# The state space part spread between the units of the input projection, with one matmul group per state group and one Toeplitz kernel

### Which function is being tuned?

```python
z = rms_norm(x, g_norm) @ p['w_in']
oa, shift_new, s_new = rwkv7_mix(z[..., :A_COLS], shift_prev, s_rwkv, p)
ob, hr, hi = s5_mix(z[..., A_COLS:], h_re, h_im, p)   # 32 groups of 16 channels, 64 complex states each
y = x + jnp.concatenate([oa, ob], axis=-1) @ p['w_out']
...
    lam_bar = jnp.exp(lam_dt)
    b_bar = ((lam_bar - 1.0) / lam)[..., None] * b
    bu = jnp.einsum('gpc,btgc->btgp', b_bar, uf.reshape(bsz, t, N_GROUPS, GROUP_CH))
    _, h = lax.associative_scan(combine, (cnt, bu), axis=1)
...
    y = jnp.real(jnp.einsum('gcp,btgp->btgc', c, h)).reshape(bsz, t, D_B) + p['d'].astype(f32) * uf
    y = jax.nn.gelu(y)
    y = y * jax.nn.sigmoid(y @ p['w_glu'].astype(f32))
```

### Which lines change?

The S5 rounds are issued between halves of units 4 to 17 of the projection (`S5_AT`, `beside`), and on VectorE and ScalarE between the evacuations. Each group gets its own product with a dense operand of 64 rows instead of half of a block-diagonal one. Only the Toeplitz kernel's first block row is computed; it is stored to DRAM and eight loads per round put its shifted copies into a 128x128 tile per group (`toeplitz`). The relayouts of inputs and of outputs go through DRAM too. The skip term `d` is added into the kernel's first block, so `s5_sum` goes. The samples' states move from GpSimd to VectorE. GELU reads PSUM directly. The new tiles lie in the space of `X`, which is loaded again afterwards. Weight columns are put in another order on the host. The queue that brings the weights (SP) now holds the Toeplitz transfers between weight loads.

```diff
+        UC = XF[:, 0:2560].rearrange("p (a g c) -> p a g c", a=4, g=8)
+        CL = XF[:, 2560:3712].rearrange("p (i j t c) -> p i j t c", i=2, j=4, t=L5 + 1)
+        TOE = XF[:, 3712:4736].rearrange("p (g c) -> p g c", g=8)
...
+        UD, YD = [nc.dram_tensor(n, (4, P, T), F32, kind="Internal").ap() for n in ("u_rows", "y_rows")]
+        GD = nc.dram_tensor("g_rows", (4, P, P), F32, kind="Internal").ap()
...
+            def toeplitz(j5):
+
+                sp.wait_ge(gs5_evac, j5 + 1)
+                sp.dma_start(GD[j5], GS5).then_inc(gd_out, 16)
+                sp.wait_ge(gd_out, 16 * (j5 + 1))
+                if j5 > 0:
+                    sp.wait_ge(y5_done, j5)
+                rows = GD[j5].rearrange("(g c) x -> c g x", c=16)
+                for n in range(L5):
+                    sp.dma_start(TOE[16 * (7 - n):16 * (8 - n), :, 16 * n:P], rows[:, :, 0:P - 16 * n]).then_inc(toe_in, 16)
+
+            for n in range(2, 7):
+                load_in(n)
+            toeplitz(0)
+            load_in(7)
+            load_in(8)
+            toeplitz(1)
+            load_in(9)
+            toeplitz(2)
             sp.wait_ge(w_split, 2 * N_IN)
             sp.dma_start(WG, wglu).then_inc(glu_w_in, 16)
-
+            toeplitz(3)
...
+                sp.dma_start(YD[a], UC[:, a].rearrange("p g c -> p (g c)")).then_inc(yd_out, 16)
+                sp.wait_ge(yd_out, 16 * (a + 1))
+            for a in range(4):
+                rows = YD[a].rearrange("(t c) (g n) -> g c t n", c=16, g=8)
+                for g in range(8):
+                    sp.dma_start(UF[16 * g:16 * g + 16, a], rows[g]).then_inc(y_relayout[a], 16)
+            for k in range(KT):
+                sp.dma_start(X[:, k], xT[:, k]).then_inc(x_in[k], 16)
...
-            for j5 in range(4):
-                s5_samples(j5)
...
+            def s5_transposes(j5):
 
                 pe.wait_ge(m1t_ready, j5 + 1)
...
+                if j5 > 0:
+                    pe.wait_ge(gs5_evac, j5)
+                    pe.wait_ge(xs_evac, 2 * j5)
                 for ri in range(2):
                     for j in range(4):
-                        for t2 in range(2):
-                            last = mm(PS[:, 4 + ri, j * NC5:(j + 1) * NC5], M1[:, ri, t2, j],
-                                      UR[:, j, j5, t2 * NC5:(t2 + 1) * NC5], start=(t2 == 0), stop=(t2 == 1))
+                        last = tr(PS[:, 4 + ri, j * P:(j + 1) * P], M1T[:, ri, j], IDN)
+                    last.then_inc(m1_transposed, 1)
+
+            def s5_ends(j5):
+
+                pe.wait_ge(u_relayout[j5], 16 * L5)
+                pe.wait_ge(m1_ready, 2 * j5 + 2)
+                for ri in range(2):
+                    for j in range(4):
+                        for g in range(2):
+                            q = slice(64 * g, 64 * g + 64)
+                            last = mm(PS[q, 4 + ri, j * NC5:(j + 1) * NC5], M1[:, ri, j, q], UC[:, j5, 4 * g + j],
+                                      start=True, stop=True)
                     last.then_inc(xs_done, 1)
 
-            def s5_toeplitz(j5):
-                CL = CL2[:, j5 % 2]
+            def s5_kernel(j5):
+
                 pe.wait_ge(cl_ready, j5 + 1)
-                if j5 > 0:
-                    pe.wait_ge(y5_sum, j5)
+                pe.wait_ge(bbp_ready, j5 + 1)
+                pe.wait_ge(xs_evac, 2 * j5 + 1)
                 for j in range(4):
                     for ri in range(2):
-                        mm(PS[:, 6, j * P:(j + 1) * P], M1T[:, ri, j, 4:8, :].rearrange("p a b -> p (a b)"),
-                           CL[:, ri, j, 1:5, :].rearrange("p a b -> p (a b)"), start=(ri == 0), stop=(ri == 1))
-                    for s in range(4):
+                        last = mm(PS[32 * j:32 * j + 32, 4, 0:P], BBP[:, ri, j],
+                                  CL[:, ri, j, 0:L5].rearrange("p t c -> p (t c)"), start=(ri == 0), stop=(ri == 1))
+                last.then_inc(g5_done, 1)
+
+            def s5_y(j5):
+
+                pe.wait_ge(toe_in, 16 * L5 * (j5 + 1))
+                pe.wait_ge(hs_ready, j5 + 1)
+                if j5 > 0:
+                    pe.wait_ge(g_out, j5)
+                for j in range(4):
+                    for g in range(2):
+                        q, out = slice(64 * g, 64 * g + 64), PS[:, 6 + g, j * NC5:(j + 1) * NC5]
+                        mm(out, TOE[:, 2 * j + g], UC[:, j5, 4 * g + j], start=True, stop=False)
                         for ri in range(2):
-                            last = mm(PS[32 * s:32 * s + 32, 7, j * P + 32 * s:(j + 1) * P], M1T[:, ri, j, 7, :],
-                                      CL[:, ri, j, 0:4 - s, :].rearrange("p a b -> p (a b)"),
-                                      start=(ri == 0), stop=(ri == 1))
-                last.then_inc(toe_done, 1)
-
-            def s5_y(j5):
-                CL = CL2[:, j5 % 2]
-                pe.wait_ge(toe_ready, j5 + 1)
-                pe.wait_ge(hs_ready, 2 * (j5 + 1))
-                for j in range(4):
-                    at = (j % 2) * 2 * NC5
-                    mm(PS[:, 6 + j // 2, at:at + 2 * NC5], TOE[:, 1, j], UR[:, j, j5, :], start=True, stop=False)
-                    mm(PS[:, 6 + j // 2, at + NC5:at + 2 * NC5], TOE[:, 0, j], UR[:, j, j5, 0:NC5], start=False, stop=False)
-                    for t2 in range(2):
-                        for ri in range(2):
-                            last = mm(PS[:, 6 + j // 2, at + t2 * NC5:at + (t2 + 1) * NC5],
-                                      CL[:, ri, j, 1 + 4 * t2:5 + 4 * t2, :].rearrange("p a b -> p (a b)"),
-                                      HS[:, ri, j, :], start=False, stop=(t2 == 1 and ri == 1))
+                            last = mm(out, CL[q, ri, j, 1:1 + L5].rearrange("p t c -> p (t c)"), HS[q, ri, j],
+                                      start=False, stop=(ri == 1))
                 last.then_inc(y5_done, 1)
+
+            S5_AT = {(4, 1): (s5_transposes, 0), (5, 1): (s5_ends, 0), (7, 0): (s5_kernel, 0), (9, 0): (s5_y, 0),
+                     (9, 1): (s5_transposes, 1), (10, 0): (s5_ends, 1), (10, 1): (s5_kernel, 1), (12, 0): (s5_y, 1),
+                     (12, 1): (s5_transposes, 2), (13, 0): (s5_ends, 2), (13, 1): (s5_kernel, 2), (15, 0): (s5_y, 2),
+                     (15, 1): (s5_transposes, 3), (16, 0): (s5_ends, 3), (16, 1): (s5_kernel, 3), (17, 1): (s5_y, 3)}
+
+            def beside(i):
+
+                def part(n):
+                    at = (2 * i + (n - 1) // 48, (n - 1) // 24 % 2)
+                    if n % 24 == 0 and at in S5_AT:
+                        step, j5 = S5_AT[at]
+                        step(j5)
+                return part
...
-            def s5():
-                s5_front(0)
-                s5_toeplitz(0)
-                for j5 in range(4):
-                    s5_y(j5)
-                    if j5 + 1 < 4:
-                        s5_front(j5 + 1)
-                        s5_toeplitz(j5 + 1)
...
             for i in range(2, N_IN):
-                slot("in", i, i, XHB, XLB, KT)
-            s5()
+                slot("in", i, i, XHB, XLB, KT, 0, beside(i))
...
+            def u_out(a):
+
+                act.wait_ge(unit_evac, a + 3)
+                act.dma_start(UD[a], UF[:, a].rearrange("p t n -> p (t n)")).then_inc(ud_out, 16)
+                act.wait_ge(ud_out, 16 * (a + 1))
+
+            def u_in(a):
+
+                if a == 0:
+                    act.wait_ge(xn_lo, KT)
+                    act.wait_ge(sq_ready, KT)
+                rows = UD[a].rearrange("(g c) (t n) -> t c g n", c=16, t=L5)
+                for t in range(L5):
+                    act.dma_start(UC[16 * (7 - t):16 * (8 - t), a], rows[t]).then_inc(u_relayout[a], 16)
...
+            def s5_kernel(j5):
+
+                dve.wait_ge(g5_done, j5 + 1)
+                if j5 > 0:
+                    dve.wait_ge(gd_out, 16 * j5)
+                stt(GS5[:, 0:16], MASK16, prm_col("d5", j5), PS[:, 4, 0:16], M, A)
+                v.tensor_copy(GS5[:, 16:P], PS[:, 4, 16:P]).then_inc(gs5_evac, 1)
...
-            def s5():
-                dve.wait_ge(unit_done, 2 * N_IN)
-                o(v.memset(M1T[:, :, :, :, :], 0.0))
...
+            def in_stage(steps):
+
+                dve.wait_ge(xn_lo, KT)
+                v.memset(TOE[:, :, :], 0.0)
+                o(v.memset(BBP[:, :, :, :], 0.0))
+                next(steps)
+                next(steps)
+                rstd(0)
+                evac_in(0)
+                next(steps)
+                next(steps)
+                evac_in(1)
+                next(steps)
+                next(steps)
+                evac_in(2)
                 s5_powers(0)
+                evac_in(3)
                 s5_outs(0)
+                evac_in(4)
+                for _ in range(4):
+                    next(steps)
+                evac_in(5)
+                next(steps)
+                next(steps)
+                evac_in(6)
+                next(steps)
+                dve.wait_ge(ud_out, 32)
```

(171 more changed lines are left out.)

162 lines of the change are left out of this document (57 added, 105 removed).

### What does the profiler show before the change?

How to read it: one execution, slowest core, us unless ns; L and a number is a source line. 1 busy time by engine, 2 the same in 40 slices (tenths; PEclk the granted TensorE clock), 3 DMA queues, 4 the chain that set the end, 5 groups by cost and what they waited for, 6 DMA issues and landing times.

```text
span 1776.5 us, 33771 instructions
## 1 busy us (share of the span) xinstructions
PE 1633.4 (92%) x14616; PEld 1562.8 (88%) x14616; DVE 706.9 (40%) x1260; ACT 322.7 (18%) x632; POOL 580.1 (33%) x338
## 2 busy tenths in 40 slices
PE   6997776788887999999999999999899999999999
PEld 6996765676775999999999999987799999999999
DVE  6655766676755443300132112566443310033100
ACT  4001223221212122100011011255322200021000
POOL 2342243442302233333333333312133333333332
PEclk9997676899897999999999999998999999999999
DMA  7641001000002344444444445522244444444442
GB/s 298 172 142 38 6 11 26 8 15 9 8 15 103 115 144 148 157 146 144 142 142 151 151 167 177 152 100 80 83 159 143 151 145 154 142 142 145 149 167 96
DMA packets 47514, 206.22 MB, mean 116 GB/s; under 512 B 18256, under 2 KB 19408, under 8 KB 24912
## 3 DMA queue, kind: packets, MB, share of 16 engines
q1 hardware_dynamic: 19232, 96.93, 15.8%
q0 software_dynamic: 12528, 91.23, 15.2%
q10 hardware_dynamic: 15648, 16.47, 3.1%
HBM read 195.15 MB, written 8.67 MB: 115 GB/s over the span
## 4 chain that ended last, share of the span: by engine, by line
PE 81%; DVE 10%; ACT 3%; POOL 3%; issue 2%; DMA 1%; SPq 0%; DVEq 0%; ACTq 0%; POOLq 0%
PE PS L590 20%; PE PS L592 19%; PE PS L591 19%; PE PS L565 2%; PE PS L566 2%; PE PS L567 2%; PE PS L658 2%; ACT EEA L1541 1%; PE PS L688 1%; PE PS L849 1%; PE PS L628 1%; PE PS L672 1%; PE PS L863 1%; PE PS L867 1%; PE PS L619 1%
## 5 line engine op out<-in xcount | busy, mean ns | idle before, releaser
L427 POOL TENSOR_TENSOR WL<-WR,WH 128x2048 fp32r<-128x2048 f32 x87 | 405.2, 4657 | 485.9 <-DMA WH<-in_w 476.5
L590 PE MATMUL PS<-HH,WH 128*128 128x320 f32 x1344 | 416.8, 310 | 3.3 <-POOL WL L427 1.8
L592 PE MATMUL PS<-HH,WL 128*128 128x320 f32 x1344 | 415.9, 309 | 0.0
L590 PE MATMUL PS<-XH,WH 128*128 128x320 f32 x1120 | 348.4, 311 | 0.9 <-DVE VP L2272 0.5
L591 PE MATMUL PS<-XL,WH 128*128 128x320 f32 x1120 | 346.2, 309 | 0.0
L592 PE MATMUL PS<-XH,WL 128*128 128x320 f32 x1120 | 346.1, 309 | 0.0
L591 PE MATMUL PS<-HL,WH 128*128 128x320 f32 x896 | 276.9, 309 | 0.0
L590 PEld LDWEIGHTS PS<-HH,WH 128*128 128x128 f32 x1344 | 252.9, 188 | 5.0 <-issue 2.7
L592 PEld LDWEIGHTS PS<-HH,WL 128*128 128x128 f32 x1344 | 252.9, 188 | 0.0
L590 PEld LDWEIGHTS PS<-XH,WH 128*128 128x128 f32 x1120 | 210.3, 188 | 4.2 <-issue 3.2
L591 PEld LDWEIGHTS PS<-XL,WH 128*128 128x128 f32 x1120 | 210.4, 188 | 0.1
(11 more groups left out here) (398 smaller groups left out, 2278.9 us busy)
## 6 DMA issues: line engine op xcount, KB each, us to landing
WH<-in_w POOLq DMA_DIRECT2D x87, 1024.0 KB, 5.3
WR<-in_w SPq DMA_DIRECT2D x87, 1024.0 KB, 4.9
X<-in_xT SPq DMA_DIRECT2D x8, 320.0 KB, 10.7
out<-X ACTq DMA_DIRECT2D x8, 320.0 KB, 3.1
x_spill<-X ACTq DMA_DIRECT2D x7, 320.0 KB, 5.9
X<-x_spill ACTq DMA_DIRECT2D x7, 320.0 KB, 5.6
UR<-UF ACTq DMA_DIRECT2D x16, 80.0 KB, 4.3
UF<-UR SPq DMA_DIRECT2D x64, 20.0 KB, 1.8
```

Source lines behind the costliest of these rows:

```text
L427: nc.gpsimd.tensor_tensor(WL[:, r], WR[:, r], WH[:, r].bitcast(F32), ALU.subtract).then_inc(w_split, 2)
L590: mm(out, wh[:, k, wc], xh[:, k, cols], start=(k == 0), stop=False)
L592: last = mm(out, wl[:, k, wc], xh[:, k, cols], start=False, stop=(k == kt - 1))
```

### How long did it take before?

| | value |
|---|---|
| time, median of 3 runs | 1785.09 us (1780.69 to 1786.46) |
| profiled execution | 1778.31 us, span 1776.5 us |
| mean granted TensorE clock in it | 0.949 |
| busy PE / DVE / ACT / POOL | 92% / 40% / 18% / 33% of the span |
| chain that ended last | PE 81%, DVE 10%, ACT 3%, POOL 3%, issue 2%, DMA 1% |

### What was predicted before the run?

The prediction took TensorE to bound the projection, with VectorE taking part back: 128 us removed, less 36 of TensorE work, 6 of tail and 12 for VectorE, gives 74 us net. It predicted 1711 us, 8 times in 10 between 1688 and 1737.

### What happened to the run time?

Run time went down by 1.3%.

| | before | after |
|---|---|---|
| median | 1784.11 us (1780.69 to 1786.46, 4 runs) | 1760.51 us (1758.42 to 1763.08, 4 runs) |
| ratio to before | | 0.987, 95% interval 0.9848 to 0.9892 |
| span of the profiled execution | 1776.5 us | 1759.6 us |
| mean granted clock | 0.949 | 0.940 |

The kernel is faster by 1.3%, 23.6 us by the medians, where 74 us were forecast. The separate stage is gone, and most of what it took has come back inside the projection.

The account below looks back on a forecast made before the run.

Parts of the forecast that it names:

- The direction, and the stage removed: S5 stage behind the projection: about 128 us removed, nearly all on the path, its work then filling the projection; faster 0.94.
- The clock: Projection: TensorE the limit at a granted clock of 0.99; the summed gain included no term for a fall.
- way to a slower kernel: Projection: interleaved waits stop TensorE in nearly every unit, clock falls, about 128 us added, ending near 1795 us; slower 0.04.
- TensorE's share: S5 work inside the projection: 56 of 177 instructions, 7 us by count, taken as 9 a round, 36 for four.
- VectorE and GpSimd: Projection rounds: VectorE about 34 us with GpSimd's weight splits, TensorE needing 30; 12 us more over three rounds.
- The Toeplitz transfers: Transfers for the Toeplitz copies in the projection: about a unit and a half of slack, except in the last round.
- 18 foreseen: Projection waits: 12 us over three rounds for VectorE, and 6 us for the last round's tail.

### Why was the prediction wrong?

**Where the time is.** The kernel got faster by 23.6 us because the state space stage of 128 us behind the projection is gone, while the projection grew from an end at 149.6 us to one at 257.4. The main cause of the small gain is the output product of each round and the wait in front of it. The product takes 13.7 us, 54.8 us in the four rounds (0 to 3), as it runs at 1.2 GHz and in an order in which weight loads hide badly where the row count changes. With the same product half a unit later (a unit is 48 matmuls of the projection, 7 us) and its 64-row matmuls in alternating row halves, and nothing else changed, the kernel took 1717.37 us instead of 1760.51 (0.9627 and 0.987 of the kernel before). That is 43 of the 50 us that the forecast missed, and it includes the waits of 4.4, 3.6 and 4.6 us in front of three of the products.

**The direction, and the stage removed.** The forecast said that some 128 us would leave the path and that TensorE would do the work inside the projection. That held: the last sum began at 277.57 us before, the last product ends at 257.4 us now, and the later stages start about 20 us earlier.

**The clock: this step failed.** The sum of the forecast took the units of the projection at the full level and had no term for a fall; the lower level stood only in its way to a slower kernel. In truth the clock fell once in each round, within the wait of 3.6 to 4.6 us in front of the product, and came back some 5 us after the product: 20.5 us at the lower level in each of the first three rounds. This costs about 32 us, an estimate from the rows at either level: four products at 13.7 us, where the same order would take 7.8 at 2.4 GHz (24 us); some 60 matmuls of the projection at 0.27 us for 0.15 (7 us); and the first end-state product at 2.4 us for 1.3 (1 us).

With the waits down to 1.1 us or none, the clock still fell in all of rounds 0 to 2, inside the product; with the waits left and the order changed it fell too. Only with both changed did it stay at 2.4 GHz through rounds 1 and 2, with products of 4.7 and 4.8 us. The Trainium skill says in "TensorE: Matmul & The Clock Gate" (What's actually happening) that the clock is set by how busy TensorE has been recently. The trace agrees at the four products before which TensorE had stopped for 3.6 to 4.6 us. The runs also show a fall with no stop: with only the later place, the clock fell 5.3 us into the product of round 1, and with the new order as well it did not. So the order of the product bears on the clock too; how is not shown.

**TensorE's share: a wrong count, a size that came near by luck.** The forecast took 56 of 177 instructions of a round, 7 us of 22.15, and set it at 9, so 36 us in all. The count is wrong: the 177 in the profile count a float32 product as two instructions, the 56 counted products, and the round has 104. By that rule it would have been 13 us. The output product was not cut down at all: it has 48 instructions before and after, 10.7 us before and 13.7 now at the same lower level, and the 3 us more are of the size of its 16 changes between 128 and 64 rows, at 0.22 us each (an estimate). At the full level a round would take 7.8 us for the output product and about 2.8 for the rest (transposes 0.9, end states 1.3, kernel 0.6), 42 us in four rounds against the 36 set. Measured, with the lower level, were some 67 us.

**VectorE and GpSimd: the size held, in part for another reason.** The forecast said that VectorE, with 34 us a round and held by GpSimd's splits, would make TensorE wait 12 us over three rounds, and allowed 6 us for the last. Measured in front of the products were 12.6 and 3.6 us. But VectorE was not the limit of a round: it was busy for some 26 us of 44 to 45. What TensorE waited for were single steps. In the first and third round a split did hold VectorE: a copy of 0.28 us took 4.59 beside one and an instruction of 0.43 us took 4.89, and the products came 4.4 and 4.6 us late. In the second it was the Toeplitz copies.

**The Toeplitz transfers: the slack was too small.** The forecast gave them a unit and a half of slack. In the second round they took 13.9 us from the kernel row (144.41 us) to the landing of the last copy (158.26), where TensorE was back for the product after 10.3, and so it waited 3.6 us. The long part was the store, 5.2 us just behind a weight load of 1 MB; in the fourth round, without one, it took 1.5 us, and with that the copies would have been there at about 154.6 us, when TensorE was (an estimate). That the load is the cause is read from the traces; no run takes only it away.

**The first end states: left out.** The largest wait, 13.4 us, was for another engine and had no term in the forecast. ScalarE issued three relayouts, each behind the end of a store, before it copied the powers that the first end-state product needs. With the copies put ahead, that wait was gone; 5.0 us of it came back at the next copy on ScalarE, and the kernel took 1751.96 us (0.9839 of the kernel before). Another 5.1 us were waits for PSUM banks.

**The sum.** About 32 us of lower clock, 6 of TensorE's work and 15 of waits (34.7 measured, less 18 foreseen and 1.9 that the projection had before) make 53 us more at the end of the projection, and 50 us were missing in the whole time. With the product's later place, its new order and ScalarE's earlier copies together the kernel took 1709.44 us, near the forecast's 1711. That is what the idea gives when those terms are mended, not what the change as made gives. How the 43 us divide between clock, order and wait isn't settled more finely, as each edit changes what the others find.

**The way to a slower kernel.** The forecast put it near 1795 us, with 128 us more for a projection at the lower level. This does not follow from its own sum: 1711 and 128 are 1839 us. The stop of TensorE in nearly every unit did not come about.

### What carries over to other kernels?

Before work is put between the matmuls of a stage at the full clock, take its own time from its own rows, with the clock level and the order of operands, and not by a count of instructions, since float32 products count double. Where 64-row products stand next to each other, let them alternate between the row halves and keep the 128-row ones together. Place a step half a unit behind the latest time at which its inputs are ready: around waits of 3.6 to 4.6 us the clock was at its lower level for 20.5 us with the old order of the product, and for 13.7 with the new. An engine that issues transfers in program order, each behind the end of another, holds up its own work behind them: here copies on ScalarE that TensorE waited 13.4 us for. And a small transfer on the path should not start just behind a large one: 64 KB took 5.2 us there, 1.5 alone.

### What did the runs show that was not expected?

- An output product of 48 float32 instructions of 80 columns took 13.7 us in one order and 8.5 in another at 1.2 GHz, and 4.7 at 2.4 GHz in the better one. Per 64-row instruction: 0.27, 0.135 and 0.075 us.
- A change between 128-row and 64-row matmuls added 0.22 us at 1.2 GHz. Instructions of the two row halves in turn started 0.007 us apart, where neighbours with the same rows started 0.214 us apart.
- The clock fell without a wait in front: in the kernel whose output products only stand half a unit later, that of round 1 (the second) began at 154.00 us, right behind a projection matmul, and had a mean granted clock of 0.78.
- Two gains of 17 and 16 us gave 43 together. With either cause left, the clock fell in each of the first three rounds; with neither, in one of them.
